# Sums of squares of query and key by two one-pass matmuls each, in a hybrid encoder layer

### Which function is being tuned?

```python
def rms_norm(x, gain):
    xf = x.astype(jnp.float32)
    y = xf * lax.rsqrt(jnp.mean(xf * xf, axis=-1, keepdims=True) + EPS)
    return (y * gain.astype(jnp.float32)).astype(x.dtype)

def chunked_rel_attention(q, k, v, g_q, g_k, rel_bias):   # q,k,v: (B,S,H,64)
    q = rms_norm(q, g_q)
    k = rms_norm(k, g_k)
    ...
    p = jax.nn.softmax(logits, axis=-1)
    out = jnp.einsum('bhcqk,bckhd->bcqhd', p.astype(v.dtype), v_band)
```

### What does the change do?

Each square is now rounded to a float32r high part by a second ACT operation, DVE subtracts to get the low part, and two float32r matmuls with a float32r matrix of ones add them up. ACT's copy of the raw projection comes behind both squares. In the slots the query's sum stays ahead of the second head's transposes on PE, and the key's comes behind them. ACT splits the second head's transposed probabilities (`pt_split_hi(s, 1)`) ahead of the norms, and DVE makes their low part ahead of the Newton step.

```diff
@@ ACT: proj_a
+                act(qk_hi[:, i, :], ps[:, bank, :], ACT.Square)
+                act(sq[:, i, :], ps[:, bank, :], ACT.Square).then_inc(proj_sq, 1)
                 act(qk_raw[:, i, :], ps[:, bank, :], ACT.Copy).then_inc(proj_raw, 1)
-                act(sq[:, i, :], ps[:, bank, :], ACT.Square).then_inc(proj_sq, 1)
@@ ACT: slot_a
                     proj_a(t + 1, 1, PROJ[1], b + 2, True)
-                    o_part(s, 0)
-                    norms_a(t, HEAD[0] + 1)
                 else:
...
-                    o_part(s, 0)
+                o_part(s, 0)
                 pt_split_hi(s, 1, False)
+                if proj == "A":
+                    norms_a(t, HEAD[0] + 1)
                 hi_at(b + 3, 1, half + 1)
@@ DVE: new function, called behind lo(N_VA + 1, 1) in the prologue
+            def squares_lo(t, i):
+                d.wait_ge(proj_sq, t + 1)
+                v.tensor_tensor(qk_lo[:, i, :], sq[:, i, :], r32(qk_hi[:, i, :]), ALU.subtract).then_inc(sq_lo_ready, 1)
@@ DVE: slot_a
                 pt_split_lo(s, 0)
...
+                else:
+                    squares_lo(t, 0)
                 lo(b + 2, 0)
...
+                else:
+                    squares_lo(t + 1, 1)
                 o_sum_up(s, 0)
+                pt_split_lo(s, 1)
                 if proj == "A":
                     newton_half_q(s + 1)
-                pt_split_lo(s, 1)
                 lo(b + 3, 1)
@@ PE: sumsq
-                pe.wait_ge(proj_sq, t + 1)
-                mm3(ps[:, bank, :], ones_heads[:, :], sq[:, i, :], start=True, stop=True).then_inc(ss_done, 1)
+                pe.wait_ge(sq_lo_ready, t + 1)
+                mm3(ps[:, bank, :], ones_heads_r[:, :], qk_lo[:, i, :], start=True, stop=False)
+                mm3(ps[:, bank, :], ones_heads_r[:, :], qk_hi[:, i, :], start=False, stop=True).then_inc(ss_done, 1)
@@ PE: slot_a
                 output(s, 0)
                 if proj == "A":
                     sumsq(t, 0, HEAD[0] + 1)
+                transposes(s, 1)
+                if proj == "A":
                     sumsq(t + 1, 1, HEAD[0] + 2)
-                transposes(s, 1)
+                    pe.wait_ge(proj_raw, t + 1)
...
                 output(s, 1)
+                if proj == "A":
+                    pe.wait_ge(proj_raw, t + 2)
...
                 tile_of(b + 3, 1, PROJ[1])
```

More of the change, by code:

```diff
@@ L96, in build @@
         ones_all = sb("ones_all", [P, P])
+        ones_heads_r = sb("ones_heads_r", [P, P], F32R)
         g_row = sb("g_row", [KD, P])
@@ L178, in build @@
         v_stored, v_b_stored = sem("v_stored"), sem("v_b_stored")
-        proj_raw, proj_sq = sem("proj_raw"), sem("proj_sq")
+        proj_raw, proj_sq, sq_lo_ready = sem("proj_raw"), sem("proj_sq"), sem("sq_lo_ready")
         ss_done, ms_done, lnq_done, expq_done, newton_step, rn_ready = (
@@ L826, in _ @@
             v.memset(ones_heads[HD:P, HD:P], 1.0).then_inc(heads_step, 1)
+            d.wait_ge(heads_step, 2)
+            v.tensor_copy(ones_heads_r[:, :], ones_heads[:, :]).then_inc(heads_step, 1)
             d.wait_ge(gmix_in_psum, 1)
@@ L890, in _ @@
             lo(N_VA + 1, 1)
+            squares_lo(0, 0)
+            squares_lo(1, 1)
             lo(N_VA + 2, 0)
```

### Where does the old version spend its time?

The page is one execution under the profiler, slowest core; times in us unless marked ns, Lnnn a source line. Parts: engine busy times, 40 slices in busy tenths (PEclk is TensorE's granted clock), DMA queues, the critical chain, the costliest instruction groups (busy, mean ns, idle before and its releaser), DMA issues.

```text
span 848.4 us, 11815 instructions
## 1 busy us (share of the span) xinstructions
PE 835.1 (98%) x3953; PEld 691.2 (81%) x3953; DVE 522.7 (62%) x715; ACT 386.6 (46%) x556; POOL 143.3 (17%) x118
## 2 busy tenths in 40 slices
PE   5999999999999999999999999999999999999998
PEld 4788888888888888888888888888888888888886
DVE  5435779768668676555545676677766667433334
ACT  6434776666645554433445363333333334322221
POOL 2200322310110070000002312222222223100000
PEclk9999999999999999999999999999999999999999
DMA  6333233222222233332343323333333333222223
GB/s 203 101 100 88 63 99 100 74 75 75 75 74 74 71 116 87 100 99 89 98 137 111 100 75 100 97 90 91 94 98 99 99 99 99 100 98 93 89 92 122
DMA packets 126634, 81.50 MB, mean 96 GB/s; under 512 B 5028, under 2 KB 116360, under 8 KB 126608
## 3 DMA queue, kind: packets, MB, share of 16 engines
q1 hardware_dynamic: 125936, 79.04, 30.7%
q0 software_dynamic: 672, 2.12, 1.0%
HBM read 79.03 MB, written 2.12 MB: 96 GB/s over the span
## 4 chain that ended last, share of the span: by engine, by line
PE 98%; DVE 1%; DMA 1%; ACT 0%; SPq 0%; issue 0%; DVEq 0%
PE ps L1232 30%; PE ps L1234 29%; PE ps L1233 29%; PE ps L1325 2%; PE ps L1315 2%; PE ps L1340 1%; PE ps L1339 1%; PE ps L1286 1%; DMA x_in<-in_x_dram 1%; DVE out_sb L1222 1%; PE ps L1257 0%; PE ps L1474 0%; PE ps L1503 0%; PE ps L1308 0%; ACT squares L472 0%; PE ps L1510 0%
## 5 line engine op out<-in xcount | busy, mean ns | idle before, releaser
L820 DVE TENSOR_TENSOR w_lo<-w_raw,w_hi 128x1024 fp32r<-128x1024 f32 x141 | 172.9, 1226 | 181.1 <-ACT w_hi L465 143.1
L1232 PE MATMUL ps<-h_lo,w_hi 128*128 128x512 f32 x704 | 277.6, 394 | 1.2 <-DVE h_lo L845 1.2
L1234 PE MATMUL ps<-h_hi,w_lo 128*128 128x512 f32 x704 | 274.2, 389 | 0.0
L1233 PE MATMUL ps<-h_hi,w_hi 128*128 128x512 f32 x704 | 274.1, 389 | 0.0
L465 ACT ACTIVATE w_hi<-w_raw 128x1024 fp32r<-128x1024 f32 x126 | 133.6, 1060 | 305.2 <-PE ps L1234 305.2
L1232 PEld LDWEIGHTS ps<-h_lo,w_hi 128*128 128x128 f32 x704 | 132.2, 188 | 28.8 <-issue 2.0
L1234 PEld LDWEIGHTS ps<-h_hi,w_lo 128*128 128x128 f32 x704 | 132.1, 188 | 27.9
L1233 PEld LDWEIGHTS ps<-h_hi,w_hi 128*128 128x128 f32 x704 | 132.3, 188 | 26.6 <-issue 0.2
L1232 PE MATMUL ps<-w_lo,a_hi 128*128 128x512 f32 x176 | 68.5, 389 | 0.0
L1233 PE MATMUL ps<-w_hi,a_hi 128*128 128x512 f32 x176 | 68.5, 389 | 0.0
L1234 PE MATMUL ps<-w_hi,a_lo 128*128 128x512 f32 x176 | 68.5, 389 | 0.0
(11 more groups left out here) (187 smaller groups left out, 1122.9 us busy)
## 6 DMA issues: line engine op xcount, KB each, us to landing
w_raw<-in_w_in_dram SPq DMA_DIRECT2D x104, 256.0 KB, 3.1
w_raw<-in_w_up_dram SPq DMA_DIRECT2D x88, 256.0 KB, 3.1
w_raw<-in_w_down_dram SPq DMA_DIRECT2D x44, 256.0 KB, 2.8
w_raw<-in_w_out_dram SPq DMA_DIRECT2D x16, 256.0 KB, 2.9
x_in<-in_x_dram SPq DMA_DIRECT2D x4, 512.0 KB, 6.6
bias_rev<-rel_bias_rows POOLq DMA_DIRECT2D x8, 256.0 KB, 3.5
x_re<-in_x_dram SPq DMA_DIRECT2D x2, 1024.0 KB, 6.2
w_raw<-in_w_branch_a_dram SPq DMA_DIRECT2D x8, 256.0 KB, 2.8
```

The source lines that it names most:

```text
L820: v.tensor_tensor(w_lo[:, slot, :], w_raw[:, slot, :], r32(w_hi[:, slot, :]), ALU.subtract)\
L1232: mm3(dst, l_hi, r_lo, start=start, stop=False, **kw)
L1233: mm3(dst, l_hi, r_hi, start=False, stop=False, **kw)
L1234: return mm3(dst, l_lo, r_hi, start=False, stop=stop, **kw)
```

### How fast was the old version?

| what | before |
|---|---|
| median of 3 runs | 849.34 us (849.29 to 850.13) |
| profiled execution, time | 850.05 us |
| profiled execution, span | 848.4 us |
| PE busy | 835.1 us (98%) |
| DVE, ACT, POOL busy | 522.7, 386.6, 143.3 us |
| granted TensorE clock, share of full speed | 1.0 |
| matmul records of the sums of squares (L1286) | 16, median 592 ns |
| ACT's copy pt_hi of the second head in slot 0 (L562) | at 93.26 us, 1.23 us |

### What was predicted before the run?

TensorE was taken as busy 98% of the span, with each slot's tail bound by VectorE's chain. The prologue's 0.85 us saving less about 0.6 us given back in three slots left about 0.3 us: 849.0 us, range 846.8 to 851.0.

### Did it help?

The kernel needs nearly the same time, 0.39% more.

| | before | after |
|---|---|---|
| median | 849.38 us (849.24 to 850.13, 6 runs) | 853.08 us (852.34 to 853.39, 6 runs) |
| ratio | | 1.0039, 95% interval 1.0029 to 1.0049 |
| profiled execution: time, span | 850.05, 848.4 us | 853.39, 851.3 us |
| PE, DVE, ACT, POOL busy | 835.1, 522.7, 386.6, 143.3 us | 833.3, 532.1, 390.2, 141.9 us |
| granted TensorE clock | 1.0 | 1.0 |

The change makes the kernel slower by 3.7 us, or 0.39%. (Its time grew by 3.3 us, 0.4 us more than its span. What lies outside the span no row shows.)

The account below looks back on a forecast made before the run.

Parts of the forecast that it names:

- The prologue pair: Prologue: the query-key pair there keeps its full saving of 0.85 us, since nothing waits closely behind it.
- TensorE's saving in a slot: First three attention slots: four one-pass matmuls replace a pair's two sums of squares (1.77 us), saving TensorE about 0.85 us.
- The slot's tail: End of each slot: VectorE's chain ends only 0.22 us before TensorE takes up the next slot's scores, which need it.
- the 0.2 us that the prediction allowed: Each slot: the most TensorE can gain, about 0.2 us, unless the chain to the sum of the outputs moves too.
- The norms were estimated 1.7 us later: ScalarE in the slots: with the second head's high part put ahead, the norms end some 1.7 us later.
- a chain on VectorE that starts 0.2 us later: VectorE in the slots: pt_lo (1.48 us) runs during the wait for the norms, so the chain starts about 0.2 us later.
- the scores would start 0.1 to 0.3 us later than now: Next slot's scores on TensorE: start 0.1 to 0.3 us later; three slots give back about 0.6 us.
- strongest way to the other side: Slots: GpSimd's later Newton half delays weight split and hats by 1.2 us a slot, about 852.5 us; chance of slower 0.19.

### Why was the prediction wrong?

The kernel took 853.08 us after 849.38; 849.0 us was forecast, with 846.8 to 851.0 us as the range.

**The main cause.** In each of three attention slots the new order puts the Newton step of the query and the weight split of tile b+3 directly behind each other on VectorE, and GpSimd's multiply of the key's Newton step then runs against the weight split. That split took 2.31 us instead of 1.21 us, TensorE waited 1.4 us for it, and each slot became 1.15 to 1.27 us longer. The new order without the split squares took 854.43 us; the split squares in the old order took 848.53 us. A count of VectorE's collisions with GpSimd, from the weight split to the sum of the outputs, fits the first of these slots in four kernels:

| kernel | VectorE operations made longer there | slot 0 |
|---|---|---|
| before | query's hat (1.77 us instead of 0.69) | 30.56 us |
| with the change | weight split (2.31 instead of 1.21), query's hat (1.77) | 31.71 us |
| with the change, the multiply held until the weight split has ended | query's scaling (1.67 instead of 0.75), key's hat (1.77) | 31.52 us |
| the same, and GpSimd's next operation held until query and key are split | query's scaling (1.67) | 30.46 us |

**The sum for one slot**, from slot 0's start of scores, in VectorE's chain up to the sum of the outputs:

| step | before | after | difference |
|---|---|---|---|
| the Newton step begins | 19.66 us | 21.18 us | +1.52 |
| pt_lo in the chain (start to next start) | 1.40 | 0 | -1.40 |
| weight split (start to next start) | 1.13 | 2.23 | +1.10 |
| sum of the outputs ends | 30.34 | 31.55 | +1.21 |

(For instance 19.66 is 92.87 less 73.21, and 31.55 is 103.34 + 0.69 less 72.48.) The scores follow this chain, and the slot grew by 1.15 us.

**What held.** The prologue pair keeps its gain: forecast 0.85 us, measured 0.85 us (from its sums to the first scores, 40.05 and 39.20 us). TensorE's saving in a slot was forecast as 0.85 us and is 0.79 us (from the first sum to the second matmul of the next tile, 3.10 and 2.31 us). The slot's tail is bound by VectorE's chain and not by TensorE's queue: with the split squares in the old order, the slots got only 0.17 to 0.25 us shorter, close to the 0.2 us that the prediction allowed. The norms were estimated 1.7 us later and came 1.52 us later, and pt_lo took 1.40 us of that back.

**The step that failed.** The prediction went from a chain on VectorE that starts 0.2 us later to "the scores would start 0.1 to 0.3 us later than now": it took the chain as otherwise as long as before. The start was right, since the later norms and pt_lo together come to +0.12 us. The length was not: the chain grew by 1.10 us, and the sum of the outputs ended 1.21 us later. pt_lo (the low part of the second head's transposed probabilities) had a second part to play before. It reads PSUM, and it took 1.48 us against GpSimd's multiply, the same as elsewhere; it stood where the multiply ran, and shielded the weight split. Moving it away exposed the split.

The prediction named a collision of GpSimd with the weight split and the hats as its strongest way to the other side, 1.2 us a slot and 852.5 us, and gave slower times only 0.19. The size was right and the split was hit; the hats lost nothing new, since the query's hat met GpSimd before as well. The trace of before had the evidence: that hat took 1.77 us beside GpSimd's o_lo, and the key's 0.69 us when GpSimd was idle.

The Trainium skill, page "SBUF — State Buffer", section "Who interferes with whom", says that a VectorE instruction with two SBUF inputs contends with a GpSimd instruction that reads SBUF, that the port pair they share is an exclusive lock, and that the order of issue decides which of the two is blocked. The trace agrees: the weight split (two SBUF inputs), begun 0.39 us behind the multiply, goes from 1.21 to 2.31 us and ends 1.09 us after it, and pt_lo, with one input in PSUM, stays at 1.48 us. Held back until the split had ended, the same multiply lengthened the query's scaling, also of SBUF inputs, to 1.67 us.

**What stays open.** The median grew by 3.7 us and the profiled span by 2.9 us. The spans of the other executions account for most of the rest. Six of the changed kernel have a median of 851.25 us, and two sets of executions of the kernel before, measured beside the experiments, 847.9 and 847.8 us: the span grew by about 3.4 us, and the profiled execution before, with 848.4 us, was one of the longer ones. The time outside the span grew as well, from 1.62 to 1.72 us before to a median of 1.89 us; with the new order and float32 squares it was 1.62 to 1.71 us. What takes it, and where the profiled execution before lost its half microsecond, no run shows. Nor was it tested apart that pt_lo is spared because it reads PSUM; the runs show that it was never longer.

### What carries over to other kernels?

When an operation is taken out of an engine's queue to fill an idle stretch, look at what ran on the other engines beside it: it may have stood where another operation would be slowed. Here VectorE's operations with two SBUF operands lost about 1 us each beside GpSimd, and the one that reads PSUM lost nothing: that is the one to put beside GpSimd's work. Holding back the colliding operation can just move the collision to the next link; here it moved twice, first to the scaling of the query and the key's hat, and then into the next slot. So price the whole chain, and count the collisions in it, before and after.

A saving on the busiest engine is worth what the wait at the end of its stage allows: the pairs of sums gave TensorE about 0.8 us each in the prologue and in the first slot, and only the prologue's came out in full.

### What did the runs show of the hardware?

- A float32 matmul of 512 columns appears as two records here (16 records for 8 matmuls). A pair of them and the two matmuls' way back to pace took 1.94 us in the prologue, and four float32r matmuls in their place 1.14 us, 0.80 us less.
- A collision costs the VectorE operation close to what GpSimd's has left, not a share of its speed: the split, the scaling and the hats, alone 1.21, 0.75 and 0.69 us, began when GpSimd's operation had 1.1 to 1.2 us left, and each lost 0.9 to 1.1 us.
- In these runs the one that started first was the one not slowed. In the kernel before, the weight split began at 96.35 us, ahead of GpSimd's o_lo at 96.46; the split took 1.21 us and o_lo 2.24 us, where o_lo took 1.27 us when held until VectorE had split query and key.
